# Mixture-of-experts trunk: a ring of 18 half-matrices in place of 12, and the expert loops written out

### What is the reference?

```python
h = rmsnorm(x, norm_ffn[l])
g_logits = h @ w_group                       # 4 groups, top 1
e_logits = (h @ w_expert) of that group      # 8 experts in a group, top 2
gates = softmax(top 2) * softmax(g_logits)[group]
# each of the 32 experts, on the tokens that chose it:
hb = silu(xb @ w_gate[e]) * (xb @ w_up[e])   # 1024 -> 512
y  = (hb @ w_down[e]) * gate                 # 512 -> 1024
x  = x + sum of y over the two experts of each token
```

### What was edited?

The place of the halves becomes a ring of 18 slots in the order in which they are used: the loads are numbered, and load n goes to slot n % 18 once the unit (gate and up of one half, or one half of down) that used load n - 18 is done. The router's transposed tokens hT, 16 KB of each partition, no longer have their own memory but lie under the last two slots, so loads 0 to 15 are issued during the router block and loads 16 and 17 after its logits. The loops of the expert block are written out on all engines, with constants for what was computed from the loop's counter. GpSimd's copy of the pair's index column into a tile of its own goes away.

```diff
-        hT = sb("hT", [KT, S])
+        hT = T["e_raw"][:, SLOTS - SPARE:SLOTS, :].rearrange("p a (k s) -> p (a k) s", s=S)
...
-            for e, w, half in FIRST[:2]:
-                load_half(sp, l, T, args, sem, e, e, w, half)
+            for n in range(4):
+                load_piece(sp, l, T, args, sem, n)
...
-            for e, w, half in FIRST[2:]:
-                load_half(sp, l, T, args, sem, e, e, w, half)
+            for n in range(4, SLOTS - SPARE):
+                load_piece(sp, l, T, args, sem, n)
             sp.wait_ge(sem["h_stored"], 16 * TT)
...
+            sp.wait_ge(sem["logits"], TT)
+            for n in range(SLOTS - SPARE, SLOTS):
+                load_piece(sp, l, T, args, sem, n)
...
-SLOTS = 12
-PER = 6
+SLOTS = 18
+SPARE = 2
...
-def place_of(par, w, half):
-
-    return PER * par + (2 * half + w if w < 2 else 4 + half)
-
-
-def load_half(sp, l, T, args, sem, par, e, w, half):
-
-    place = place_of(par, w, half)
-    sp.dma_start(T["e_raw"][:, place, :], expert_weights(args)[w][l, e][:, HALF_W * half:HALF_W * (half + 1)]
-                 ).then_inc(sem[f"w{place}"], 16)
-
-
-FIRST = [(e, w, half) for e in range(2) for half in range(2) for w in range(2)] + \
-        [(e, 2, half) for e in range(2) for half in range(2)]
+UNITS_OF = [(0, "up", 0), (0, "up", 1)]
+for _e in range(1, NE):
+    UNITS_OF += [(_e, "up", 0), (_e, "up", 1), (_e - 1, "down", 0), (_e - 1, "down", 1)]
+UNITS_OF += [(NE - 1, "down", 0), (NE - 1, "down", 1)]
+UNIT_AT = {u: n for n, u in enumerate(UNITS_OF)}
+PIECES = [(e, w, half) for e, kind, half in UNITS_OF for w in ((0, 1) if kind == "up" else (2,))]
+PIECE_AT = {p: n for n, p in enumerate(PIECES)}
+
+
+def unit_of(n):
+
+    e, w, half = PIECES[n]
+    return UNIT_AT[(e, "up" if w < 2 else "down", half)]
+
+
+def load_piece(sp, l, T, args, sem, n):
+
+    e, w, half = PIECES[n]
+    sp.dma_start(T["e_raw"][:, n % SLOTS, :], expert_weights(args)[w][l, e][:, HALF_W * half:HALF_W * (half + 1)]
+                 ).then_inc(sem[f"w{n % SLOTS}"], 16)
...
-            def load_gate_up(b, par):
-
-                for half in range(2):
-                    halves_used(sp, up_half_done(b - 2, half))
-                    sp.sem_inc(sem["sp_passed"], 1)
-                    for w in range(2):
-                        load_half(sp, l, T, args, sem, 1 - par, b + 1, w, half)
-
-            def load_down(b, par):
-
-                for half in range(2):
-                    halves_used(sp, down_half_done(b - 2, half))
-                    sp.sem_inc(sem["sp_passed"], 1)
-                    load_half(sp, l, T, args, sem, par, b, 2, half)
-
             with sp.If(r > 0):
-                for e, w, half in FIRST:
-                    load_half(sp, l, T, args, sem, e, e, w, half)
-            for half in range(2):
-                sp.wait_ge(sem["used"], half + 1)
-                for w in range(2):
-                    load_half(sp, l, T, args, sem, 0, 2, w, half)
-            for half in range(2):
-                sp.wait_ge(sem["used"], up_half_done(0, half))
-                for w in range(2):
-                    load_half(sp, l, T, args, sem, 1, 3, w, half)
-            load_down(2, 0)
-            with sp.Fori(0, (NE - 4) // 2) as p:
-                load_gate_up(2 * p + 3, 1)
-                load_down(2 * p + 3, 1)
-                load_gate_up(2 * p + 4, 0)
-                load_down(2 * p + 4, 0)
-            load_down(NE - 1, 1)
+                for n in range(SLOTS):
+                    load_piece(sp, l, T, args, sem, n)
+            for n in range(SLOTS, len(PIECES)):
+                sp.wait_ge(sem["used"], unit_of(n - SLOTS) + 1)
+                load_piece(sp, l, T, args, sem, n)
 
         @block.gpsimd
         def _(pool):
             def gather(pair):
 
-                column = idx[:, pair:pair + 1] if isinstance(pair, int) else idx[:, bass.ds(pair, 1)]
-                pool.tensor_copy(idx1[:], column).then_inc(sem["idx_copied"], 1)
-                pool.wait_ge(sem["idx_copied"], pair + 1)
-                if not isinstance(pair, int):
-                    pool.sem_inc(sem["pool_passed"], 1)
-                pool.indirect_dma_start(xg[:], None, T["h_dram"], bass.IndirectOffsetOnAxis(ap=idx1[:, 0:1], axis=0)
+                pool.indirect_dma_start(xg[:], None, T["h_dram"],
+                                        bass.IndirectOffsetOnAxis(ap=idx[:, pair:pair + 1], axis=0)
                                         ).then_inc(sem["gathered"], 16)
 
             pool.wait_ge(sem["idx_ready"], 1)
             gather(0)
-            for q in (1, 2):
+            for q in range(1, PAIRS):
                 pool.wait_ge(sem["xg_turned"], q)
                 gather(q)
-            with pool.Fori(0, PAIRS - 3) as p:
-                pool.wait_ge(sem["xg_turned"], p + 3)
-                gather(p + 3)
 
             pool.wait_ge(sem["xg_turned"], PAIRS)
             pool.dma_reset(range(sem["gathered"].num, sem["gathered"].num + 1))
...
             for half in range(2):
-                gate_up_half(0, 16, half)
-            body(0, 0, 1)
-            with pe.Fori(0, PAIRS - 2) as p:
-                body(2 * p + 1, 1, p + 2)
-                body(2 * p + 2, 0, p + 2, p)
-            body(NE - 3, 1, PAIRS)
-            body(NE - 2, 0, None, PAIRS - 2)
+                gate_up_half(0, half)
+            body(0, 1)
+            for p in range(PAIRS - 2):
+                body(2 * p + 1, p + 2)
+                body(2 * p + 2, p + 2, p)
+            body(NE - 3, PAIRS)
```

More of the change, by code:

```diff
@@ L1255, in expert_block @@
         idx = sb("idx", [PAIRS], I32)
-        idx1 = sb("idx1", [1], I32)
         act_g = sb("act_g", [DE])
@@ L1267, in expert_block, with unit_done @@
         block = ctx.enter_context(nc.Block())
[L1269 to L1283, removed]
+        def unit_done(eng, e, kind, half):
+            eng.wait_ge(sem["used"], UNIT_AT[(e, kind, half)] + 1)
         @block.sync
         def _(sp):
-            def load_gate_up(b, par):
-                for half in range(2):
-                    halves_used(sp, up_half_done(b - 2, half))
-                    sp.sem_inc(sem["sp_passed"], 1)
-                    for w in range(2):
-                        load_half(sp, l, T, args, sem, 1 - par, b + 1, w, half)
-            def load_down(b, par):
-                for half in range(2):
-                    halves_used(sp, down_half_done(b - 2, half))
-                    sp.sem_inc(sem["sp_passed"], 1)
-                    load_half(sp, l, T, args, sem, par, b, 2, half)
-            with sp.If(r > 0):
-                for e, w, half in FIRST:
-                    load_half(sp, l, T, args, sem, e, e, w, half)
-            for half in range(2):
-                sp.wait_ge(sem["used"], half + 1)
-                for w in range(2):
-                    load_half(sp, l, T, args, sem, 0, 2, w, half)
-            for half in range(2):
-                sp.wait_ge(sem["used"], up_half_done(0, half))
-                for w in range(2):
-                    load_half(sp, l, T, args, sem, 1, 3, w, half)
-            load_down(2, 0)
-            with sp.Fori(0, (NE - 4) // 2) as p:
-                load_gate_up(2 * p + 3, 1)
-                load_down(2 * p + 3, 1)
-                load_gate_up(2 * p + 4, 0)
-                load_down(2 * p + 4, 0)
-            load_down(NE - 1, 1)
+            with sp.If(r > 0):
+                for n in range(SLOTS):
[3 more added lines that the diff above has]
+                load_piece(sp, l, T, args, sem, n)
         @block.gpsimd
@@ L1347, in _, with landed, gate_up_half @@
             ident = cst("ident")
-            def gate_up_half(e_par, landed, half, adds=()):
-                for w in range(2):
-                    pe.wait_ge(sem[f"w{place_of(e_par, w, half)}"], landed)
+            def landed(n):
+                pe.wait_ge(sem[f"w{n % SLOTS}"], 16 * (n // SLOTS + 1))
+                return raw[:, n % SLOTS, :]
+            def gate_up_half(e, half, adds=()):
+                e_par = e % 2
+                source = [landed(PIECE_AT[(e, w, half)]) for w in range(2)]
                 for k in range(4):
@@ L1357, in gate_up_half @@
                                          xs[:, kt, CAP * e_par:CAP * e_par + CAP],
-                                         raw[:, place_of(e_par, w, half), 512 * k:512 * k + 512],
+                                         source[w][:, 512 * k:512 * k + 512],
                                          start=(kt == 0), stop=(kt == KT - 1))
@@ L1363, in gate_up_half, with down_half @@
                         send_back(q, i)
-            def down_half(par, landed, half, adds=()):
-                pe.wait_ge(sem[f"w{place_of(par, 2, half)}"], landed)
+            def down_half(e, half, adds=()):
+                source = landed(PIECE_AT[(e, 2, half)])
                 for k in range(2):
@@ L1371, in down_half @@
                         last = pe.matmul(yp[CAP * c:CAP * c + CAP, :], hs[:, f, :],
```

(81 more changed lines are left out.)

### What did one profiled run look like?

The page is one execution under the profiler, slowest core; times in us unless marked ns, Lnnn a source line. Parts: engine busy times, 40 slices in busy tenths (PEclk is TensorE's granted clock), DMA queues, the critical chain, the costliest instruction groups (busy, mean ns, idle before and its releaser), DMA issues. The chain is left out here.

```text
span 1789.0 us, 21783 instructions
## 1 busy us (share of the span) xinstructions
PE 1593.2 (89%) x7628; PEld 893.0 (50%) x7628; DVE 758.1 (42%) x1426; ACT 414.7 (23%) x770; POOL 51.1 (3%) x80
## 2 busy tenths in 40 slices
PE   3979999759999999999868999996699999999995
PEld 2768888553333333333256797875433333333331
DVE  3364335332444443434445634453234443443434
ACT  3523444211111111111235243342011111111112
POOL 0000000000000000000000000000000000000000
PEclk9979999859999999999988899997699999999998
DMA  6211211189999999999541121015799999999992
GB/s 212 89 36 37 71 48 48 41 319 376 421 421 421 421 421 421 421 422 421 226 167 36 36 71 60 25 46 197 282 421 421 422 421 421 422 421 421 421 422 119
DMA packets 89915, 471.75 MB, mean 264 GB/s; under 512 B 12288, under 2 KB 25088, under 8 KB 40576
## 3 DMA queue, kind: packets, MB, share of 16 engines
q1 hardware_dynamic: 85248, 454.19, 62.6%
q0 software_dynamic: 4608, 16.78, 2.4%
HBM read 464.65 MB, written 6.29 MB: 263 GB/s over the span
## 5 line engine op out<-in xcount | busy, mean ns | idle before, releaser
L1356 PE MATMUL pz<-e_raw,xs 128*64 128x512 f32 x2048 | 495.0, 606 | 29.3 <-DMA e_raw<-in_expert_w_up 26.5
L1516 DVE TENSOR_TENSOR x<-x,side 128x512 f32<-128x512 f32 x256 | 175.4, 688 | 238.7 <-PE side L1390 237.8
L1356 PEld LDWEIGHTS pz<-e_raw,xs 128*64 128x64 f32 x2048 | 132.5, 137 | 271.8 <-issue 263.9
L1371 PE MATMUL pz<-e_raw,hs 128*64 128x512 f32 x1024 | 248.9, 609 | 6.2 <-DVE hs L1503 6.2
L792 DVE TENSOR_TENSOR w_lo<-raw,w_hi 128x384 fp32r<-128x384 f32 (+1 forms) x160 | 95.4, 610 | 188.3 <-ACT w_hi L641 187.9
L1460 ACT ACTIVATE act_g<-pz 64x512 f32<-64x512 f32 x64 | 37.7, 590 | 578.4 <-PE pz L1356 578.4
L437 PE MATMUL pz<-w_hi,a_hi 128*128 128x384 f32 (+1 forms) x448 | 166.4, 371 | 4.2 <-ACT arena L688 2.2
L1531 DVE SCALAR_TENSOR_TENSOR y_lo<-pz,weight_of,y_hi 64x512 fp32r<-64x512 f32 x128 | 95.9, 750 | 171.7 <-ACT y_hi L1467 169.6
L437 PE MATMUL pz<-w_hi,a_lo 128*128 128x384 f32 (+1 forms) x448 | 161.3, 360 | 0.0
L437 PE MATMUL pz<-w_lo,a_hi 128*128 128x384 f32 (+1 forms) x448 | 161.2, 360 | 0.0
L1467 ACT ACTIVATE y_hi<-pz,weight_of 64x512 fp32r<-64x512 f32 x128 | 87.4, 683 | 298.6 <-PE pz L1371 297.0
(11 more groups left out here) (223 smaller groups left out, 1492.4 us busy)
## 6 DMA issues: line engine op xcount, KB each, us to landing
e_raw<-in_expert_w_gate SPq DMA_DIRECT2D x128, 1024.0 KB, 21.1
e_raw<-in_expert_w_up SPq DMA_DIRECT2D x128, 1024.0 KB, 23.2
e_raw<-in_expert_w_down SPq DMA_DIRECT2D x128, 1024.0 KB, 22.2
raw<-in_w_in SPq DMA_DIRECT2D x12, 1536.0 KB, 6.8
raw<-in_w_in SPq DMA_DIRECT2D x4, 2048.0 KB, 12.8
raw<-in_w_out SPq DMA_DIRECT2D x4, 2048.0 KB, 7.8
h_rows<-h SPq DMA_DIRECT2D x8, 512.0 KB, 7.3
x<-in_x SPq DMA_DIRECT2D x1, 2048.0 KB, 7.9
```

The lines of the kernel that those rows point to most:

```text
L1356: last = pe.matmul(gu[e_par][CAP * w:CAP * w + CAP, :], xs[:, kt, CAP * e_par:CAP * e_par + CAP], raw[:, place_of(e_par, w, half), 512 * k ...
L1371: last = pe.matmul(yp[CAP * c:CAP * c + CAP, :], hs[:, f, :], raw[:, place_of(par, 2, half), D * k + 512 * c:D * k + 512 * c + 512], start ...
L1516: dve.tensor_tensor(to, to, sums[i % 2][:], ALU.add).then_inc(sem["combined"], 1)
```

### How fast was the old version?

| what | value |
|---|---|
| device time, median of 3 | 1788.05 us |
| the profiled execution: its own time, its span | 1790.77 us, 1789.0 us |
| TensorE busy | 1593.2 us (89%) |
| VectorE, ScalarE, GpSimd busy | 758.1, 414.7, 51.1 us |
| DMA: bytes, mean rate over the span | 471.75 MB, 264 GB/s |
| DMA rate in the slices of the two expert stages | 421 to 422 GB/s in nearly all |
| mean granted TensorE clock | 0.945 of full speed |

### What was expected?

The DMA's pace, once the lead is spent, was taken to bound the expert stages, with TensorE the limit after the change. Removing 26.5 us of waits less 2 x 3.7 gave 19 us, 1788 to 1769 us, range 1761 to 1783.

### Did it help?

The kernel now needs 0.76% less time.

The changed kernel took 1774.91 us (median of 9 runs, 1764.09 to 1781.55) against 1788.62 us before (9 runs, 1783.49 to 1794.12): ratio 0.9924, 95% interval 0.9903 to 0.9946, 13.7 us less. The profiled execution of the changed kernel took 1768.94 us, its span is 1767.1 us, 21.9 us less than the span before.

The account below looks back on a forecast made before the run.

Parts of the forecast that it names:

- The stage runs first from its lead, then at the pace of the DMA: Expert stage of each layer: a pair needs 31.1 us of DMA, 29.6 us of TensorE; waits for weights total 26.5 us.
- Six more halves, 14.9 us of DMA, are more than the 13.2 us of waiting per layer: Around the router's end: six extra loads fill about 15 us of unused DMA per layer, removing nearly all 26.5 us.
- Writing out the loops brings nothing: Expert block: the loops cost TensorE nothing visible, so writing them out should gain nothing.
- The first gather lands 4.1 us later per layer: Start of each expert stage: the first gather falls among six extra loads, taking 8.5 us instead of 4.4.
- Leaving out the index copy gives 0.4 us per layer: Before the first gather: dropping the index copy returns some 0.4 us, 0.28 us of gap and 0.18 us of copy.
- The way to the slower side: Experts: code fetches stall about 30 pairs by 1 us, first gather costs 4 us more per layer; 1807 us; slower 0.08.
- The sum of 19: Whole kernel: 26.5 us of waits removed less 2 x 3.7 us taken back, giving 19 us less.

### Why was the prediction right in its direction and range, and which terms were off?

The prediction was 1769 us (1761 to 1783), 19 us less than before; measured were 1774.91 us against 1788.62, 13.7 us less, and 15.6 us less by the stages of the traces with the mixers left out. **The main cause of the gain is the larger lead of the weight loads**: six more halves (half-matrices of 1 MB) are loaded while the router still runs, when the DMA had been unused for about 15 us per layer, and TensorE's waits for weights in the expert stages fell from 26.5 to 4.6 us. With everything else of the change kept and only the ring at 12 slots, those waits were 28.1 us and the kernel took 1799.5 us against 1793.4 before; with 16 slots 13.6 us and 1782.9; with 18 slots 4.6 us and 1772.7, all on the same chip.

Step by step:

- *The stage runs first from its lead, then at the pace of the DMA: 31.1 us for a pair of experts against TensorE's 29.6.* Right. In the kernel before the pairs take 29.60 us and, behind the eighth, 31.1 us; in the changed kernel 29.42 us almost to the end.
- *Six more halves, 14.9 us of DMA, are more than the 13.2 us of waiting per layer, so nearly all 26.5 us go.* Mis-sized: 21.9 us went. TensorE with its loops written out runs away from the DMA by 31.1 - 29.42 = 1.7 us for each pair instead of 1.5, so the need of a layer is 13.2 + 2.5 = 15.7 us, more than the 14.9. With 12 slots just this need shows: 13.9 us of waiting and 1.7 us of matmuls at a fallen clock in the first layer, 14.2 and 1.4 in the second. 15.7 less 14.9 leaves 0.8 us; measured are 2.2 and 2.4. A slot more was worth some 2.2 us of waiting per layer and not the 2.5 us that its load takes: 15.6 us with 12 slots (with the fallen clock), 6.7 to 6.9 with 16, 2.2 to 2.4 with 18. Why it is less is not known.
- *Writing out the loops brings nothing.* This step failed, in both directions. A pair takes 0.18 us less, 14 pairs in each of two layers, 5.0 us. That is gained only with the larger ring: with 12 slots the pairs ran at 29.42 us as well, and the saving went into the waits. It was not measured with the loops kept and the ring large. And the way from the first layer's experts back to the second mixer's first load takes 5.6 us instead of 2.1. It took 5.5 us with 12 slots too, and 4.7 to 5.6 us in all five traces of written-out code, so the size of the ring is not its cause. In that stretch the trace of the changed kernel has 3 + 1 packets on the two instruction queues, and that of the kernel before none; that the engines wait there for code is a reading that fits, and was not isolated. On 0.18 us: the Trainium skill, in "Advanced Engine Details and Errata", section "Control Flow Timing", gives about 108 ns for a compare-and-branch and 51 ns for a plain branch, together 159 ns, near the 180 ns that a round of the loop took longer here; that the branches are what cost them was not isolated.
- *The first gather lands 4.1 us later per layer, in the midst of the extra loads.* Right: from its issue to the first expert matmul 12.0 us instead of 7.9, 8.1 us in both layers. The gather itself lands in 8.5 and 8.6 us. The cause is shown: with the six extra loads held back until the gather had landed, the first matmul came after 8.0 us again. But holding them cost more than it gave, 1784.3 against 1772.7 us. The Trainium skill, in "DMA: Bandwidth & Descriptors", section "Queues, rings and completion order", says that each DMA engine takes packets from its queues in turn. By that rule a gather beside a full weight queue shares the engines with it; the trace agrees, with 8.5 us for the median gather, issued among weight loads, and 4.4 us for the first one, issued when there were none, of the kernel before.
- *Leaving out the index copy gives 0.4 us per layer.* Right in sign, and about half of it came: the routers, up to the gather's issue, are 0.25 and 0.2 us shorter.
- *The way to the slower side: code fetched for every pair stalls TensorE while the DMA is saturated.* It did not happen: TensorE is busy for all of the 200 us from 500 to 700 with the DMA at 420 GB/s, though the instruction queues moved 1.36 MB over the whole execution instead of 0.78. The only price of that kind that the traces may hold is the turn.

The sum with the measured terms: waits -21.9, written-out rounds -5.0, gathers +8.1, turn +3.5, routers -0.5, the end +0.2: 15.6 us less, as in the traces. The sum of 19 was off by the 4.6 us of waiting that stayed and the 3.5 us of the turn, and 5.0 us came back from the written-out rounds. So part of its closeness is luck: it had put both the turn and the rounds at nothing, and the two errors partly cancel.

What is left between that and the 13.7 us of the medians (20.7 us on the other chip) is within what the mixers alone move: they take 650.8 to 659.2 us in six profiled executions with the same code, longer as the granted clock is lower. The runs of the median were not traced, so where their difference lies is not shown.

### What carries over to other kernels?

Where two limits of a stage are close, read the rhythm of its rounds along the stage, not its busy share: the round at which the rhythm changes tells how long the lead lasts, and the difference of the two rhythms, multiplied by the rounds left, tells what a larger lead can bring. A saving on the engine that isn't the limit (here 0.18 us in a pair) is worth nothing until the other limit has been moved, and then it also uses the lead up sooner. Loads moved into an idle time of the DMA delay what else used that time; here a gather that starts the stage lost 4 us per layer, less than the 11 us of waiting that the loads beside it took away.

### What did the runs show of the hardware?

- A short wait can cost TensorE more than its length. After waits for weights of 1.94 us or less (1.94 in the kernel with 16 slots, 1.5 in the kernel before) 12 matmuls took 2.79 or 2.80 us; after 1.97 us (the loads held until the gather had landed), 2.29 and 2.70 us (12 slots) they took 4.49, 4.49 and 4.23 us, at a granted clock of 0.95 for the pair. The lowest clock seen in the windows is 0.50, that is 1.2 of 2.4 GHz; the matmuls behind each of these waits took 1.4 to 1.7 us more. The stage need not grow by that: where the DMA set the pace, TensorE waited less in the next pair (0.30 us and nothing instead of 1.5). Whether 1.97 us would always do it, one case can't tell. The Trainium skill, in "TensorE: Matmul & The Clock Gate", section "What's actually happening", has two states of the clock, 1.2 GHz after idling and 2.4 GHz when busy; the windows agree, with 0.50 from 390 to 400 us, where TensorE was busy for 1.20 of 10 us, and 1.00 from 500 to 700 us, where it was busy throughout.
- The same program's time moves by 1% (1783.57 to 1802.76 us in 24 runs) with the mean granted clock (0.949 to 0.934), so a change of this size needs either many runs or the stages of the traces.
